# Hybrid decoder layer on one core: the first inverse image of the DeltaNet tiles loaded through ScalarE's queue, one softmax step ahead of the residual, and fill matmuls and a branch product set elsewhere

## The chip, the cores and the metric

The kernel runs on one core of one Trainium2 chip. The metric is the device time of one execution in microseconds, from the runs given for the kernel before: 2868.61 us median of 3 (2867.28 to 2873.4).

## The reference, cut to what matters

One layer of a decoder: 2048 tokens, 1024 features, everything in float32. A combined projection feeds two mixers, whose outputs are gated, added and projected back; a SwiGLU follows.

```python
mod = silu(c) @ ada_w + ada_b
h   = rms_norm(x) * (1 + scale1) + shift1
proj = h @ w_in       # attention q, k, v | DeltaNet q, k, v | beta, decay | out gate | two branch gates
o_attn = sliding_window_attention(q, k, v, sinks)       # window 128, softmax over 128 + 128 keys and a sink
o_dn   = gated_delta_rule(q, k, v, g, beta)             # inverts a unit lower triangular matrix per chunk
merged = sigmoid(gA) * (o_attn @ w_branch[A]) + sigmoid(gB) * (norm(o_dn) * silu(z) @ w_branch[B])
x = x + gate1 * (merged @ w_out)
x = x + gate2 * swiglu(rms_norm(x) * (1 + scale2) + shift2)
```

## The kernel before, in words

**Tiling.** The sequence is cut into 4 blocks of 512 tokens (`for b in range(NB)`), a block into 4 tiles of 128 (t = 0 to 3). A block goes through the convolutions, the token projections, the *mixers*, the branch products and the output products; after each odd block the feed-forward part of two blocks follows. All of it is one program, written out for each engine by hand. The five engines run their own lists in order, and the order of the text is the order of the work. They meet at semaphores only: `wait_ge` holds an engine, and everything behind it in its list, until a count is reached.

**A float32 product** is three TensorE matmuls on 128x512 tiles: the weights are split by ScalarE into a rounded part (`split` at L1074, `w_hi`) and by VectorE into the rest (L1616, `w_lo`), and hi*hi, lo*hi and hi*lo are added. `split_gate(g)` is that split for gate unit g + 2; ScalarE's and VectorE's lists each have one.

**Mixers.** TensorE has 16 gate units of 24 such matmuls each (384 in a block). They wait for little, and serve as filler: `fill(n)` issues the next n of them, between the small products of attention and DeltaNet that need other engines' results. `fill(111 * (t + 1) - left[0])` brings the count to a fixed place after tiles 0 and 1. The attention of tiles 0 and 1 runs while VectorE inverts the blocks of all four tiles at once (`sweeps`, 31 columns). Then two things run together for t = 2, 3: the attention of tile t and the DeltaNet step of tile c = t - 2; then DeltaNet tiles 2 and 3 alone.

**The inverse images.** When the sweeps are done (`inverted`), SyncE writes the inverses of tile 0 to a DRAM image (`first_t`, 4 transfers), ScalarE transposes the inverses (`end_inverse`, L1379), SyncE writes the transposes (`first_u`, 4 transfers, L739), loads image t of tile 0 (`lc_t`, L750), writes the other tiles' inverses (`imaged_t`, L743), waits for `first_u`, loads image u of tile 0 (`lc_u`, L750) and writes the other transposes (`imaged_u`, L747). `tri_loaded` counts the loads; TensorE's `level_x(0)` (L2741) waits for all three of tile 0.

**A DeltaNet step c** on TensorE: `level_x` (x_prod), `level_y` (y_prod), `keys_state` (ks_prod), `level_x2`, `level_u`, `solve`, `delta_products` (kv_prod), and later `turn_delta` (L2800), which transposes the normalised output. VectorE answers with `merge_t` (L2083) after level_y, `residual` (L2091) after keys_state, `merge_u`, `update_state`, `out_mean`, `out_gated` (L2118) and `delta_out` (L2123). Two waits matter here: `keys_state(0)` waits for `t_merged`, that is for `merge_t(0)`, because both use the same PSUM bank; `level_x2(0)` waits for `r_ready`, that is for `residual(0)`.

**An attention tile t**: `turn_attention` (L2494) transposes q and k that VectorE prepared (`prepare(b, t, 0..4)`, whose step 1 waits for a power that GpSimd takes), `score(t, 0)` and `score(t, 1)` (L2699; the second waits for `max_scores(t, 0)` on VectorE, L2048 to L2054), `turn_probs` (L2709, two halves, each waits for ScalarE's `normalise`, L1364), `attend` (L2721, two halves, each waits for VectorE's `split_probs`, L2060).

**The end of the mixers.** ScalarE splits the DeltaNet output (`oD_hi`, L1477) once `delta_out(3)` is done, VectorE takes the rest (`oD_lo`, L2212), and the branch products (L2882, 12 matmuls each) begin: `branch(i, 0)` uses attention's output, `branch(i, 1)` DeltaNet's. `branch(0, 1)` is the first that waits for `oD_lo`:

```python
                    if i == 0:
                        pe.wait_ge(oT_ready.sem, oT_ready.at(b, side + 1))
```

Of the kernel before, what the change touches and what calls it, by code (L numbers as in the profile page):

```python
# [238 lines left out]
def layer_program(nc, x, cond, pos, ada_w, ada_bc, g1, g2, qkg, sinks, a_log, dt_bias, conv_w,  # L239
# [349 lines left out]
    summed = sig("summed", 2 * NT)  # L589
    tri_loaded = [sig(f"tri_loaded{k}", 96) for k in range(2)]  # L590
    vr_loaded, ak_loaded = sig("vr_loaded", 64), sig("ak_loaded", 128)
# [61 lines left out]
    with nc.Block() as block:  # L653
# [3 lines left out]
        def _(sp):  # L657
# [72 lines left out]
            def write_images(b):  # L730

                sp.wait_ge(inverted.sem, inverted.at(b, 1))
                if b == 0:
                    sp.wait_ge(zeroed, 16 * 2 * NT)
                for n in range(NBASE):
                    sp.dma_start(base_blocks(image_t, n)[0:DN_HEADS], inv_c[first_rows(n)[0], :, :]).then_inc(first_t.sem, 16)
                sp.wait_ge(transposed.sem, transposed.at(b, 1))
                for n in range(NBASE):
                    sp.dma_start(base_blocks(image_u, n)[0:DN_HEADS], nt_c[first_rows(n)[0], :, :]).then_inc(first_u.sem, 16)  # L739
                sp.wait_ge(first_t.sem, first_t.at(b, 16 * NBASE))  # L740
                load_image(0, image_t, lc_t)
                for n in range(NBASE):
                    sp.dma_start(base_blocks(image_t, n)[DN_HEADS:NC], inv_c[first_rows(n)[1], :, :]).then_inc(imaged_t.sem, 16)  # L743
                sp.wait_ge(first_u.sem, first_u.at(b, 16 * NBASE))
                load_image(0, image_u, lc_u)
                for n in range(NBASE):
                    sp.dma_start(base_blocks(image_u, n)[DN_HEADS:NC], nt_c[first_rows(n)[1], :, :]).then_inc(imaged_u.sem, 16)  # L747
# [302 lines left out]
        def _(act):  # L1050
# [183 lines left out]
            for b in range(NB):  # L1234
# [154 lines left out]

                def keep_x(t):  # L1390
                    act.wait_ge(x_prod.sem, x_prod.at(b, t + 1))
                    act.activation(block_of(lc_x, 1, 0, BASE), block_of(chain(t), 1, 0, BASE), ACT.Copy)
# [45 lines left out]
                act.wait_ge(at_ssq.sem, at_ssq.at(b, 3))  # L1438
                squares(3)
                for t in (2, 3):  # L1440
                    g, c = 4 + 2 * t, t - 2
# [134 lines left out]
        def _(dve):  # L1576
# [318 lines left out]
            for b in range(NB):  # L1895
# [230 lines left out]
                def split_gate(g):  # L2126

                    split(b, U_GATE + g + 2)

                first = 0  # L2130
                for t, (n0, n1, n2) in enumerate(((4, 5, 8), (4, 6, 4))):
# [21 lines left out]
                    for half in range(2):  # L2153
                        split_probs(t, half)
                    if t == 0:
                        split_gate(g + 2)
                    for step in range(1, 5):
                        prepare(b, t + 1, step)
                    split_gate(g + 3)
                    if t == 0:  # L2160
                        sweeps(first + n0 + n1, n2)
                    first += n0 + n1 + n2
                for t in (2, 3):
# [3 lines left out]
                    if t < NT - 1:  # L2167
                        prepare(b, t + 1, 0)
                        dve.wait_ge(qk_turned.sem, qk_turned.at(b, t + 1))
                        for step in range(1, 5):  # L2170
                            prepare(b, t + 1, step)
                    merge_t(c)
                    residual(c)
                    max_scores(t, 0)
                    if c:
                        out_gated(c - 1)
                    max_scores(t, 1)
# [184 lines left out]
        def _(pe):  # L2362
# [185 lines left out]
            for b in range(NB):  # L2548
# [153 lines left out]

                def turn_probs(t):

                    pe.wait_ge(maxed.sem, maxed.at(b, 2 * t + 2))
                    for g in range(2):
                        pe.wait_ge(probs_ready.sem, probs_ready.at(b, 2 * t + g + 1))
                        for h in range(4):
                            last = pe.transpose(m(g)[:, h, :], sc[:, 4 * g + h, 0:P], ident[:, :])  # L2709
                        last.then_inc(probs_turned.sem, 1)  # L2710

                def attend(t):

                    for g in range(2):
                        pe.wait_ge(probsT_ready.sem, probsT_ready.at(b, 2 * t + g + 1))
                        for part, tile in enumerate((t, t - 1)):
# [12 lines left out]
                def level_x(t):  # L2729
# [5 lines left out]
                    if t == 0 and b < 2:  # L2735
                        pe.wait_ge(ada_read, 8 + 4 * b)
                    pe.wait_ge(tri_loaded[t % 2].sem, tri_loaded[t % 2].at(b, 48 * (t // 2 + 1)))
                    nt, tt = lc_nt[t % 2], lc_t[t % 2]
# [6 lines left out]
                def level_y(t):  # L2745

                    pe.wait_ge(x_ready.sem, x_ready.at(b, t + 1))
                    uu = lc_u[t % 2]
                    for h in range(DN_HEADS):
# [53 lines left out]
                for t in range(2):  # L2803
# [6 lines left out]
                    fill(32)  # L2810
                    turn_probs(t)
                    fill(22 if t == 0 else 30)
                    attend(t)
                    fill(111 * (t + 1) - left[0])
                for t in (2, 3):
# [5 lines left out]
                    score(t, 0)  # L2821
                    fill(6 if c == 0 else 0)
                    keys_state(c)
                    fill(4 if c == 0 else 10)
                    level_x2(c)
# [6 lines left out]
                    solve(c)  # L2832
                    fill(10)
                    turn_probs(t)
                    delta_products(c)
                    fill(2)
                    attend(t)
                    fill(5)
                level_x(2)
# [25 lines left out]
                fill(16 * 24)  # L2865
                turn_delta(3)

# [18 lines left out]

                branch(0, 0)
                branch(1, 0)
                branch(0, 1)
# [131 lines left out]
```

## Time and profile before

| | |
|---|---|
| median of 3 runs | 2868.61 us (2867.28 to 2873.4) |
| profiled execution, span | 2869.9 us, 1.3 us above the median |
| TensorE busy | 2827.2 us, 99% of the span, so idle for 42.7 us |
| VectorE, ScalarE, GpSimd busy | 1815.7, 1238.8, 133.1 us |
| mean granted clock of TensorE | 0.996 |
| stretches of the four mixers after the first turn of attention, each to the first branch products | about 187 to 335, 575 to 723, 1608 to 1759, 1994 to 2142 us |

The profile gives the profiled execution's span, from its first to its last instruction, and no other time for it; sums are made against the 2869.9. Matmuls are pipelined, so TensorE's busy share says only where it had nothing in hand; a row of the timeline shows an instruction's start, its length and, in brackets, the idle time before it with what ended it. A length includes the pipeline's depth: successive 128x512 matmuls start 0.23 us apart although each row shows 0.39 us.

### The profile page before, as it was taken

How to read it: one execution, taken by the hardware profiler on the slowest of the kernel's cores; microseconds unless marked ns; L12 is line 12 of the kernel's file. 1: busy time of each engine (PE TensorE's matmuls, PEld its weight loads, DVE VectorE, ACT ScalarE, POOL GpSimd, SP SyncE). 2: the span in 40 equal slices, each digit the busy share in tenths (PEclk: the TensorE clock that was granted, in tenths of full speed). 3: DMA queues.
4: the chain of work that ended last, by engine and by line, in shares of the span. 5: the costliest groups of instructions: out<-in, count | busy, mean ns of one | idle time of the engine just before them, and what ended most of it. 6: DMA issues, size and time to landing. Idle time of an engine off the chain costs nothing.

```text
span 2869.9 us, 39887 instructions
## 1 busy us (share of the span) xinstructions
PE 2827.2 (99%) x14954; PEld 2329.4 (81%) x14954; DVE 1815.7 (63%) x3122; ACT 1238.8 (43%) x2232; POOL 133.1 (5%) x124
## 2 busy tenths in 40 slices
PE   9999999999999999999999999999999999999999
PEld 6887888977877888888889878788778888888887
DVE  5876566875687666657976666665757622223686
ACT  4554535554544333344445555355444311112343
POOL 0011000010020000000000110000100100000000
PEclk9999999999999999999999999999999999999999
DMA  7443353533448777785433334424343666677743
GB/s 303 158 140 101 129 177 117 189 101 105 161 165 317 294 290 294 291 341 192 136 119 107 120 99 137 148 89 151 81 141 122 223 239 232 242 246 265 298 135 102
DMA packets 222511, 523.51 MB, mean 182 GB/s; under 512 B 43248, under 2 KB 43504, under 8 KB 213360
## 3 DMA queue, kind: packets, MB, share of 16 engines
q1 hardware_dynamic: 173344, 423.40, 44.2%
q10 hardware_dynamic: 48976, 97.56, 9.0%
q8 instruction: 120, 1.97, 0.3%
q14 instruction: 71, 0.58, 0.1%
HBM read 362.03 MB, written 158.86 MB: 182 GB/s over the span
## 4 chain that ended last, share of the span: by engine, by line
PE 85%; DVE 6%; ACT 3%; DMA 2%; DVEq 2%; issue 1%; SPq 1%; POOL 0%; ACTq 0%
PE gb L2457 26%; PE mb L2501 22%; PE gb L2501 19%; PE gb L2882 5%; PE gb L2487 4%; PE mb L2726 2%; PE mb L2699 1%; PE mb L2721 1%; PE mb L2627 1%; ACT sc L1364 1%; DVE tmp_c L2068 1%; DVE w_lo L1616 1%; DVE inv_c L2071 1%; DMA ada_buf<-in_ada_w 1%; DVE a_mx L2052 1%
## 5 line engine op out<-in xcount | busy, mean ns | idle before, releaser
L2457 PE MATMUL gb<-h_hi,w_hi 128*128 128x512 f32 x1024 | 407.6, 398 | 3.9 <-DVE w_lo L1616 3.4
L2457 PE MATMUL gb<-h_lo,w_hi 128*128 128x512 f32 x1024 | 405.7, 396 | 0.0
L2457 PE MATMUL gb<-h_hi,w_lo 128*128 128x512 f32 x1024 | 405.7, 396 | 0.0
L2501 PE MATMUL mb<-t_hi,fw_both 128*128 128x512 f32 x1056 | 349.7, 393 | 9.6 <-DVE t_lo L1794 5.5
L1616 DVE TENSOR_TENSOR w_lo<-w_raw,w_hi 128x1024 fp32r<-128x1024 f32 x216 | 262.7, 1219 | 79.8 <-ACT w_hi L1074 78.9
L1074 ACT ACTIVATE w_hi<-w_raw 128x1024 fp32r<-128x1024 f32 x216 | 228.0, 1055 | 87.9 <-PE gb L2882 40.7
L2501 PEld LDWEIGHTS mb<-t_hi,fw_both 128*128 128x128 f32 x1056 | 199.9, 189 | 54.9 <-DVE t_lo L1794 8.1
L2457 PEld LDWEIGHTS gb<-h_hi,w_hi 128*128 128x128 f32 x1024 | 192.7, 188 | 52.9 <-issue 7.3
L2457 PEld LDWEIGHTS gb<-h_lo,w_hi 128*128 128x128 f32 x1024 | 192.8, 188 | 42.6 <-issue 4.8
L2457 PEld LDWEIGHTS gb<-h_hi,w_lo 128*128 128x128 f32 x1024 | 192.7, 188 | 39.9
L2501 PE MATMUL gb<-td_hi,fw_both 128*128 128x512 f32 x704 | 219.6, 390 | 0.3 <-DVE td_lo L1783 0.2
L2501 PE MATMUL mb<-t_lo,fw_both 128*128 128x512 f32 x528 | 206.9, 392 | 0.0
L1140 ACT ACTIVATE td_hi<-td_raw 128x512 fp32r<-128x512 f32 x154 | 96.5, 627 | 167.1 <-DMA td_raw<-scratch_hid 64.3
L2501 PE MATMUL mb<-td_hi,fw_both 128*128 128x512 f32 x528 | 163.4, 389 | 0.0
L1148 ACT ACTIVATE snap<-mb 128x512 f32<-128x512 f32 x88 | 52.4, 597 | 250.2 <-PE mb L2501 249.5
L2501 PEld LDWEIGHTS gb<-td_hi,fw_both 128*128 128x128 f32 x704 | 132.2, 188 | 28.8 <-issue 1.6
L1845 DVE TENSOR_TENSOR c_sum<-gb,snap 128x512 f32<-128x512 f32 x88 | 60.3, 687 | 148.7 <-PE gb L2501 148.2
L1783 DVE TENSOR_TENSOR td_lo<-td_raw,td_hi 128x512 fp32r<-128x512 f32 x154 | 105.7, 687 | 70.3 <-ACT td_hi L1140 70.0
L2501 PE MATMUL gb<-td_lo,fw_both 128*128 128x512 f32 x352 | 137.0, 389 | 0.0
L2501 PEld LDWEIGHTS mb<-t_lo,fw_both 128*128 128x128 f32 x528 | 99.9, 189 | 20.5
L2501 PE MATMUL gb<-t_hi,fw_both 128*128 128x512 f32 x352 | 115.4, 389 | 0.9 <-DVE t_lo L1798 0.9
L2501 PE MATMUL mb<-h_hi,fw_both 128*128 128x512 f32 x352 | 116.3, 390 | 0.0
(370 smaller groups left out, 5962.1 us busy)
## 6 DMA issues: line engine op xcount, KB each, us to landing
w_raw<-in_wstream SPq DMA_DIRECT2D x216, 512.0 KB, 3.6
scratch_parts<-fw_both ACTq DMA_DIRECT2D x154, 512.0 KB, 4.0
fw_both<-scratch_parts SPq DMA_DIRECT2D x154, 512.0 KB, 4.6
scratch_hid<-spill SPq DMA_DIRECT2D x22, 1792.0 KB, 7.4
td_raw<-scratch_hid SPq DMA_DIRECT2D x154, 256.0 KB, 2.9
ada_buf<-in_ada_w SPq DMA_DIRECT2D x24, 1024.0 KB, 7.7
w_raw<-in_wgate SPq DMA_DIRECT2D x34, 512.0 KB, 8.1
wq<-in_wdown SPq DMA_DIRECT2D x8, 1280.0 KB, 11.0
```

What stands on the lines that cost most here:

```text
L1074: act.activation(w_hi[s][:, :], w_raw[s][:, :], ACT.Copy).then_inc(w_high.sem, 1)
L1140: act.activation(td_hi[step % T_RING][:, :], td_raw[k][:, :], ACT.Copy).then_inc(t_high.sem, 1)
L1148: act.activation(snap[k][i % 2][:, :], bank_of(i, p), ACT.Copy).then_inc(gate_acts.sem, 1)
L1364: last = act.activation(sc[:, h, 0:P], sc[:, h, 0:P], ACT.Copy, scale=a_sm[:, h:h + 1])
L1616: dve.tensor_tensor(w_lo[s][:, :], w_raw[s][:, :], w_hi[s][:, :].bitcast(fp32), ALU.subtract).then_inc(w_ready.sem, 1)
L1783: dve.tensor_tensor(td_lo[k][:, :], td_raw[raw_slot(step)][:, :], td_hi[k][:, :].bitcast(fp32), ALU.subtract).then_inc(t_ready.sem, 1)
L1845: dve.tensor_tensor(c_sum[k][i % 2][:, :], bank_of(i, p), other[i % 2][:, :], ALU.add).then_inc(gate_sums.sem, 1)
L2457: last = pe.matmul(bank(j), w, r, start=(i == 0), stop=(i == n - 1))
L2487: last = pe.matmul(pair(j)[:, t, :], l, w, start=first, stop=final, skip_group_check=True)
L2501: done = pe.matmul(out, w, (lo if part == 1 else hi)[:, tile, :] if tile is not None else (lo if part == 1 else hi), start=(first and part ...
L2726: last = pe.matmul(out[:, h, :], lhs(h), rhs(h), start=True, stop=True)
L2882: last = pe.matmul(bank(j), w, r, start=(k == 0 and part == 0), stop=(k == 3 and part == 2))
```

## The change

1. SyncE no longer waits for `first_u` and no longer loads `lc_u` of tile 0. ScalarE waits for `first_u` after `squares(3)`, and starts that load on its own DMA queue, ahead of `split_gate(8)`. It has its own semaphore, `tri_first`, for which `level_y(0)` waits, while `level_x(0)` waits for the key part and image t alone. ScalarE's `keep_x(0)` now waits for `imaged_t`, since `lc_x` lies where `inv_c` lay.
2. VectorE's list: `split_gate(7)` stands ahead of steps 1 to 4 of `prepare` for tile 2 instead of behind them; for tile 2 `max_scores(2, 0)` stands ahead of `residual(0)`.
3. TensorE's list: fills stand between the halves of `turn_probs` (2, 3 and 2 matmuls for tiles 0, 2 and 3) and of `attend` (2 for tile 1), taken from the fills around them; three fills move from before `keys_state(0)` to behind it. The number of matmuls in a block is the same.
4. `turn_delta(3)` stands behind `branch(0, 0)` instead of ahead of it.

```diff
-                sp.wait_ge(first_u.sem, first_u.at(b, 16 * NBASE))
-                load_image(0, image_u, lc_u)
                 for n in range(NBASE):
                     sp.dma_start(base_blocks(image_u, n)[DN_HEADS:NC], nt_c[first_rows(n)[1], :, :]).then_inc(imaged_u.sem, 16)
...
                 def keep_x(t):
+                    if t == 0:
+                        act.wait_ge(imaged_t.sem, imaged_t.at(b, 16 * NBASE))
                     act.wait_ge(x_prod.sem, x_prod.at(b, t + 1))
...
                 squares(3)
+                act.wait_ge(first_u.sem, first_u.at(b, 16 * NBASE))
+                act.dma_start(lc_u[0][:, :, :], image_u[:, heads_of(0), :]).then_inc(tri_first.sem, 16)
...
                     for half in range(2):
                         split_probs(t, half)
-                    if t == 0:
-                        split_gate(g + 2)
+                    split_gate(g + 2 if t == 0 else g + 3)
                     for step in range(1, 5):
                         prepare(b, t + 1, step)
-                    split_gate(g + 3)
                     if t == 0:
+                        split_gate(g + 3)
                         sweeps(first + n0 + n1, n2)
...
                     merge_t(c)
+                    if c == 0:
+                        max_scores(t, 0)
                     residual(c)
-                    max_scores(t, 0)
                     if c:
+                        max_scores(t, 0)
                         out_gated(c - 1)
...
                     for g in range(2):
+                        if g:
+                            fill(between)
                         pe.wait_ge(probs_ready.sem, probs_ready.at(b, 2 * t + g + 1))
...
-                    pe.wait_ge(tri_loaded[t % 2].sem, tri_loaded[t % 2].at(b, 48 * (t // 2 + 1)))
+                    pe.wait_ge(tri_loaded[t % 2].sem, tri_loaded[t % 2].at(b, (32, 48, 80, 96)[t]))
...
                     pe.wait_ge(x_ready.sem, x_ready.at(b, t + 1))
+                    if t == 0:
+                        pe.wait_ge(tri_first.sem, tri_first.at(b, 16))
...
-                    turn_probs(t)
-                    fill(22 if t == 0 else 30)
-                    attend(t)
+                    turn_probs(t, 2 if t == 0 else 0)
+                    fill(20 if t == 0 else 28)
+                    attend(t, 2 if t else 0)
...
-                    fill(6 if c == 0 else 0)
+                    fill(3 if c == 0 else 0)
                     keys_state(c)
-                    fill(4 if c == 0 else 10)
+                    fill(7 if c == 0 else 10)
...
-                    fill(10)
-                    turn_probs(t)
+                    fill(9)
+                    turn_probs(t, 3 if c == 0 else 2)
                     delta_products(c)
-                    fill(2)
-                    attend(t)
-                    fill(5)
+                    fill(1)
+                    attend(t, 0)
+                    fill(4 if c == 0 else 5)
...
                 fill(16 * 24)
-                turn_delta(3)
...
                 branch(0, 0)
+                turn_delta(3)
                 branch(1, 0)
                 branch(0, 1)
```

How the instructions stand now, at the three places that the prediction speaks of. First VectorE where tile 2 begins, around `split_gate(7)` (the row `w_lo_56`) and `split_gate(8)` (`w_lo_57`). Before:

```order
L2061 TENSOR_TENSOR pT_110<-mb,gtm 128x512
L1874 TENSOR_TENSOR qk<-proj,a_rs 128x640 [waits at_rstd]
...
L1893 TENSOR_TENSOR qk<-rot_c,rot_s 128x10x8
L1616 TENSOR_TENSOR w_lo_56<-w_raw_50,w_hi_53 128x1024 [waits w_high]
L1616 TENSOR_TENSOR w_lo_57<-w_raw_51,w_hi_54 128x1024 [waits w_high]
L2036 COPY sc<-snk 128x8
```

And in the change:

```order
L2064 TENSOR_TENSOR pT_110<-mb,gtm 128x512
L1619 TENSOR_TENSOR w_lo_56<-w_raw_50,w_hi_53 128x1024 [waits w_high]
L1877 TENSOR_TENSOR qk<-proj,a_rs 128x640 [waits at_rstd]
...
L1896 TENSOR_TENSOR qk<-rot_c,rot_s 128x10x8
L1619 TENSOR_TENSOR w_lo_57<-w_raw_51,w_hi_54 128x1024 [waits w_high]
L2039 COPY sc<-snk 128x8
```

The first of the two weight splits moved past the rotation of tile 2's q and k, and each split keeps its wait for ScalarE.

Second, a little later on VectorE, `merge_t(0)` (the rows `lc_t_125` and `lc_u_127`), `residual(0)` (`lc_r`) and `max_scores(2, 0)` (`sc` to `a_mx`). Before:

```order
L2083 COPY lc_t_125<-mb 32x4x32 [waits y_prod]
L2083 COPY lc_u_127<-mb 32x4x32 x2
L2091 SCALAR_TENSOR_TENSOR lc_r<-mb,g_negc,lc_r 128x128 [waits vr_loaded,ks_prod]
L2091 SCALAR_TENSOR_TENSOR lc_r<-mb,g_negc,lc_r 128x128 x3
L2048 COPY_PREDICATED sc<-m_prev,mb 128x2x2x128 [waits own_copied]
L2052 TENSOR_REDUCE a_mx<-sc 128x4
```

And in the change:

```order
L2086 COPY lc_t_125<-mb 32x4x32 [waits y_prod]
L2086 COPY lc_u_127<-mb 32x4x32 x2
L2051 COPY_PREDICATED sc<-m_prev,mb 128x2x2x128 [waits own_copied]
L2055 TENSOR_REDUCE a_mx<-sc 128x4
L2057 TENSOR_SCALAR a_mx<-a_mx 128x4
L2094 SCALAR_TENSOR_TENSOR lc_r<-mb,g_negc,lc_r 128x128 [waits vr_loaded,ks_prod]
```

The maximum of the first score half moved ahead of the residual; what TensorE's `level_x2(0)` waits for now comes last of the three.

Third, TensorE at the end of the mixers, from the last filler to the first product that reads DeltaNet's output. Before:

```order
L2457 MATMUL gb<-h_hi,w_lo_56 128x512
L2800 MATMUL mb<-ident,t_o 128x128 [waits o_ready]
L2800 MATMUL mb<-ident,t_o 128x128 x3
L2882 MATMUL gb<-oA_hi,w_hi_54 128x512 [waits a_evac,oT_ready,w_ready]
...
L2882 MATMUL gb<-oA_hi,w_hi_52 128x512 [waits a_evac,w_ready]
...
L2882 MATMUL gb<-oD_hi,w_hi_54 128x512 [waits a_evac,oT_ready]
```

And in the change:

```order
L2461 MATMUL gb<-h_hi,w_lo_56 128x512
L2891 MATMUL gb<-oA_hi,w_hi_54 128x512 [waits a_evac,oT_ready,w_ready]
...
L2810 MATMUL mb<-ident,t_o 128x128 [waits o_ready]
L2810 MATMUL mb<-ident,t_o 128x128 x3
L2891 MATMUL gb<-oA_hi,w_hi_52 128x512 [waits a_evac,w_ready]
...
L2891 MATMUL gb<-oD_hi,w_hi_54 128x512 [waits a_evac,oT_ready]
```

Between the turn of DeltaNet's last tile and the first product on its output stood 24 matmuls, and now stand 12.

## Rows read from the trace of the kernel before

**Rows 1.** The page: busy time, share of the span and instructions of each engine.

```profile
PE 2827.2 (99%) x14954; PEld 2329.4 (81%) x14954; DVE 1815.7 (63%) x3122; ACT 1238.8 (43%) x2232; POOL 133.1 (5%) x124
```

**Rows 2.** TensorE's waits in the second block's mixers, 560 to 735 us.

```profile
PE mb L2741 <- DMA lc_u<-scratch_u: 1.5, 1, 1.5
PE mb L2699 <- DVE a_mx L2054: 0.9, 1, 0.9
PE mb L2800 <- DVE t_o L2118: 0.8, 1, 0.8
PE gb L2457 <- DVE w_lo L1616: 0.6, 1, 0.6
PE mb L2709 <- ACT sc L1364: 0.5, 1, 0.5
PE mb L2726 <- DVE lc_r L2091: 0.4, 1, 0.4
```

**Rows 3.** Timeline of VectorE, second block: start, length, instruction, idle before it.

```profile
630.72 0.81 DVE L1874 TENSOR_TENSOR qk<-proj,a_rs 128x640 f32<-128x640 f32 x1
...
633.51 2.38 DVE L1616 TENSOR_TENSOR w_lo<-w_raw,w_hi 128x1024 fp32r<-128x1024 f32 x2
...
639.27 0.83 DVE L1874 TENSOR_TENSOR qk<-proj,a_rs 128x640 f32<-128x640 f32 x1 [2.14 <-POOL a_rs L955]
...
642.20 0.28 DVE L2083 COPY lc_t<-mb 32x128 f32<-32x128 f32 x1
...
644.41 1.13 DVE L2091 SCALAR_TENSOR_TENSOR lc_r<-mb,g_negc,lc_r 128x128 f32<-128x128 f32 x4 [1.34 <-PE mb L2726]
645.46 0.73 DVE L2048 COPY_PREDICATED sc<-m_prev,mb 128x512 f32<-128x512 int8 x1
```

**Rows 4.** Timeline of ScalarE, second block: the splits for gate units 9 and 10.

```profile
630.42 1.06 ACT L1074 ACTIVATE w_hi<-w_raw 128x1024 fp32r<-128x1024 f32 x1
...
633.58 1.06 ACT L1074 ACTIVATE w_hi<-w_raw 128x1024 fp32r<-128x1024 f32 x1
```

**Rows 5.** Timeline of SyncE's queue, second block: the four writes of `first_u`.

```profile
630.56 1.60 SPq L739 DMA_DIRECT2D scratch_u<-nt_c  x4
```

**Rows 6.** The chain that ended last, third block: one `first_t` write until it landed.

```profile
1662.07 2.75 DMA scratch_t<-inv_c
```

**Rows 7.** Timeline of TensorE, second block: level_x(0), score(2, 1), turn_probs(2)'s second half, turn_probs(3).

```profile
638.46 0.56 PE L2741 MATMUL mb<-lc_t,lc_nt 32*32 32x32 f32 x16 [1.47 <-DMA lc_u<-scratch_u]
...
647.24 1.16 PE L2699 MATMUL mb<-kT,qT 64*128 64x128 f32 x16 [0.91 <-DVE a_mx L2054]
...
656.06 0.66 PE L2709 MATMUL mb<-ident,sc 128*128 128x128 f32 x4 [0.48 <-ACT sc L1364]
...
679.17 1.34 PE L2709 MATMUL mb<-ident,sc 128*128 128x128 f32 x8
```

**Rows 8.** Timelines of TensorE, ScalarE and VectorE, second block: the mixers' end.

```profile
722.03 0.66 PE L2800 MATMUL mb<-ident,t_o 128*128 128x128 f32 x4 [0.82 <-DVE t_o L2118]
...
723.51 1.92 ACT L1477 ACTIVATE oD_hi<-oT 128x2048 fp32r<-128x2048 f32 x1 [1.46 <-DVE oT L2123]
...
725.46 2.29 DVE L2212 TENSOR_TENSOR oD_lo<-oT,oD_hi 128x2048 fp32r<-128x2048 f32 x1 [1.97 <-ACT oD_hi L1477]
```

**Rows 9.** The chain that ended last, 720 to 731 us: the first three branch products.

```profile
722.69 8.34 PE gb L2882 x36
```

**Rows 10.** Timeline of TensorE, third block: level_x(0) and score(2, 1).

```profile
1671.26 0.56 PE L2741 MATMUL mb<-lc_t,lc_nt 32*32 32x32 f32 x16 [1.77 <-DMA lc_u<-scratch_u]
...
1683.14 1.16 PE L2699 MATMUL mb<-kT,qT 64*128 64x128 f32 x16 [0.91 <-DVE a_mx L2054]
```

**Rows 11.** Busy time by window; the last three columns: granted clock, DMA share, GB/s.

```profile
1675.00:1678.00 3.00, 3.00 (x13) 2.33 (x12) 0.55 (x2) 1.09 (x2) 0.00 (x0) 0.50 0.90 201
...
868.00:869.00 1.00, 1.00 (x4) 0.81 (x3) 0.91 (x2) 0.36 (x1) 0.00 (x0) 0.50 0.00 0
```

**Rows 12.** Timeline of TensorE at the start of the feed-forward part.

```profile
867.29 0.47 PE L2501 MATMUL mb<-t_hi,fw_both 128*128 128x512 f32 x1 [3.18 <-DVE c_sum L1845]
```

More of the change, by code:

```diff
@@ L589, in layer_program @@
     summed = sig("summed", 2 * NT)
-    tri_loaded = [sig(f"tri_loaded{k}", 96) for k in range(2)]
+    tri_loaded = [sig(f"tri_loaded{k}", 80 + 16 * k) for k in range(2)]
+    tri_first = sig("tri_first", 16)
     vr_loaded, ak_loaded = sig("vr_loaded", 64), sig("ak_loaded", 128)
@@ L2701, in score, with turn_probs @@
                     last.then_inc(scores.sem, 1)
-                def turn_probs(t):
+                def turn_probs(t, between):
                     pe.wait_ge(maxed.sem, maxed.at(b, 2 * t + 2))
                     for g in range(2):
+                        if g:
+                            fill(between)
                         pe.wait_ge(probs_ready.sem, probs_ready.at(b, 2 * t + g + 1))
@@ L2710, in turn_probs, with attend @@
                         last.then_inc(probs_turned.sem, 1)
-                def attend(t):
+                def attend(t, between):
                     for g in range(2):
+                        if g:
+                            fill(between)
                         pe.wait_ge(probsT_ready.sem, probsT_ready.at(b, 2 * t + g + 1))
```

## The prediction

> **What bounds the kernel.** I read four views in this order. The page first: TensorE is busy for 2827.2 us [rows 1] of a span of 2869.9, so no change of order can give more than its 42.7 idle us. Then TensorE's waits, cut to the mixers of the second block [rows 2]: six waits, 4.7 us together, and the other three blocks show the same six with nearly the same lengths. Each part of the change aims at one or two of them. So the question is what ends second at each of these waits, and for that I read the timelines of VectorE, ScalarE and SyncE beside TensorE's [rows 3 to 5, 7, 8]. The reader is to see in them that engines work off their lists in order, so that an operation starts when its operands are there *and* all ahead of it is issued. The last view is the granted clock [rows 11]: it is not at full speed everywhere.
>
> The span lies 1.3 us above the median of the runs; I work out a difference from the span and add it to the median, 2868.6. A measurement of this kernel tells about 0.2%, 5.7 us, from no change.
>
> **VectorE from the sweeps to score(2, 1).** Before, VectorE ran steps 1 to 4 of `prepare` for tile 2 from 630.72 to 633.51 (2.8 us), then the two splits, 2.38 us, so 1.2 each. Apart from a wait for GpSimd's power (2.14 us), it had nothing idle until `merge_t(0)` at 642.20, and only then waited, 1.34 us, for TensorE's `keys_state` [rows 3]. So up to 642.20 it was VectorE's list that set the pace, and TensorE's waits of 0.6 (w_lo) and 1.5 us (lc_u) [rows 2] lay beside it.
>
> The change makes this list later, not earlier. `split_gate(7)` now stands first, but its `w_hi` is ready only at 630.42 + 1.06 = 631.5 [rows 4]: 0.8 us idle. Then 1.2 for the split and 2.8 for `prepare`: 635.5. Now `split_gate(8)`. Before it, ScalarE now waits for `first_u`. It gets there at 633.6 [rows 4]; the last of the four writes starts at 630.56 + 3/4 of 1.60 = 631.8 [rows 5], and a write of that kind took 2.75 us to land [rows 6], so 634.5. I take 0.4 us to start the load (a quarter of that 1.60), so `w_hi` runs from 634.9 to 636.0, and VectorE's second split starts at 636.0. Before, it started at 633.51 + 1.2 = 634.7: the list is 1.3 us late. Behind this wait on ScalarE stand the split, `keep_qk(2)` and `keep_x(0)`; the split is the one that someone waits for.
>
> `merge_t(0)` ends at 644.41 - 1.34 + 1.3 = 644.4. `max_scores(2, 0)` follows without a gap: 1.7 us (645.46 to just before TensorE's start at 647.24 [rows 3, 7]), 646.1. Then `residual(0)`, 1.13 us, 647.25. Before, score(2, 1) could have begun 0.8 us after the residual's end (645.54 to 647.24 - 0.91), with `level_x2` and a hand-over between. That gives 648.05 against 647.24: **0.8 us later**. Swapping maximum and residual does remove VectorE's idle 1.34, and it is this that keeps the loss so small. Bounds: if `first_u` has landed when ScalarE comes, only the 0.8 of the first split is left, and score(2, 1) comes 0.3 late; if it lands another 1 us late, 1.8 late.
>
> TensorE has the same matmuls up to this place, so its 0.6 + 1.5 + 0.4 + 0.9 = 3.4 us idle [rows 2] become 4.2. Nearly all of it gathers in one wait, because `level_y(0)` and score(2, 0) come early and then `keys_state(0)` waits for `merge_t(0)`: from about 641 to 644.4, some 3.5 us. Moving three fills behind `keys_state` neither helps nor hurts there. That image u comes by ScalarE's queue I cost at nothing: VectorE's late list hides it. Without that cover TensorE would gain up to the 1.5 us.
>
> **Fill between the halves.** From score(2, 1) on, the softmax on ScalarE and VectorE leads to the second half of `turn_probs(2)`, which TensorE reached 0.48 us too early [rows 7]. That is now 0.8 later, but two more fills (12 instead of 10) are done by then, 2 x 0.23 = 0.46. Net **+0.34 us** a block. For tile 3, `turn_probs` took 1.34 for eight matmuls; four alone take 0.66 with some 0.2 of pipeline, so eight take 1.1, and a wait of 0.24 is hidden there [rows 7]. Two fills cover it: **-0.24 us**. The fills in tiles 0 and 1 move work beside work; TensorE does not wait there in the second block, and I cost them at nothing.
>
> **The turn behind branch(0, 0).** Before: the fills ended at 722.03 - 0.82 = 721.2, the turn began at 722.03, `oD_lo` was done at 725.46 + 2.29 = 727.75, which is 5.72 us after the turn's start, by way of `delta_out`, `oD_hi` (1.92) and `oD_lo` (2.29) [rows 8]. Meanwhile 24 branch matmuls of 8.34 / 36 = 0.232 us kept TensorE busy from 722.69 to 728.25 [rows 9], when it reached `branch(0, 1)`, with half a microsecond to spare. Now: `branch(0, 0)` takes 12 x 0.232 = 2.8, the turn begins at 724.0 without a wait, `oD_lo` is done at 729.75, and only `branch(1, 0)` is left to cover it, which ends at 724.0 + 0.66 + 2.8 = 727.45. `branch(0, 1)` waits 2.3 us and starts at 729.75 instead of 728.25: **+1.5 us** a block. The 0.82 is saved, and a longer wait takes its place. Bounds: the row's lengths hold in all four blocks within 0.05 us, so 1.4 to 1.6.
>
> **Sum without the clock.** 4 x (0.34 - 0.24 + 1.5) = +6.4 us; with the bounds of the first term (-0.16 to 1.34), 4.4 to 10.4.
>
> **The clock.** In the third block, TensorE waited 1.77 us at `level_x(0)`, and soon after the granted clock was 0.50, the lower of its two levels, 1.2 GHz [rows 10, 11]. From `level_x(0)` to score(2, 1) took 11.88 us there, and 8.78 in the second block [rows 7, 10], where a wait of 1.47 brought no fall: 3.1 us for a fall. After a wait of 3.18 us in the feed-forward part it fell too [rows 11, 12]. The new wait of some 3.5 us is longer than both. So I take a fall in each block at the third block's price. One is paid already, three are new: 3 x 3.1 = **+9.3 us**. Bounds: all falls gone, -3.1; a fall at the other new wait too (below). In all +15.7: 2884.3, rounded to **2884**.
>
> **Rivals.**
> - *The clock holds.* The new waits stay like the second block's. Then +6.4, or +3.3 if the third block's fall goes with its cause: 2872 to 2875. For it: three of four blocks bore 0.6 and 1.3 to 1.5 us close together. Against: one wait is now more than twice as long. Chance 0.22.
> - *Both new waits cost the clock.* `branch(0, 1)`'s 2.3 us lies between the 1.77 and the 3.18 that did. What follows is all full-width matmuls, and I take half the price, 1.6 us a block: 4 x 1.6 on top, 2891. Chance 0.15. [...]
> - *Faster: VectorE's list is not the limit.* If `merge_t(0)` ended before about 641, 2 us ahead of before, all of 3.4 + 0.5 + 0.24 us would go: -16.6 in four blocks, +6.0 for the turn, -3.1 for the fall: 2855. From a gain of 1.5 us a block on it outweighs the turn. For it: nothing but the wish that the split finds its `w_hi` ready; against: the order of the list and the 631.5. Chance 0.06.
> - *No difference:* what the mixers lose is made up where the next part waits anyway (norm, first feed-forward products): 2869. Against: those parts begin with the mixers' own outputs, so they start as late as these come. Chance 0.07.
>
> **The numbers.** The forecast has 0.50, its own range 2878 to 2889. Low 2870 takes in the first rival, high 2892 the second. Faster 0.06; within 0.2% 0.20 (the fourth rival and over half of the first); slower 0.74.
>
> **What would show it.** In the profile after: TensorE's wait for `lc_u` gone, one wait for `lc_t` (`merge_t`) of about 3.5 us in each block; score(2, 1) some 0.8 us later after the sweeps' end; ScalarE's `w_hi` for unit 10 about 1.3 us later; at the end a wait of 2.3 us for `oD_lo` in place of 0.8 for `t_o`; granted clock 0.5 for some microseconds behind the first of them in each block. I am wrong if `keys_state(0)` waits under 2 us, if `branch(0, 1)` does not wait, or if the clock stays whole.

## The result, and the profile after

| | before | after |
|---|---|---|
| median of 17 runs each, us | 2871.18 (2867.28 to 2876.77) | 2877.65 (2873.67 to 2881.39) |
| span of the profiled execution, us | 2869.9 | 2879.6 |
| mean granted clock of TensorE in it | 0.996 | 0.994 |

The ratio is 1.0021, with a 95% interval from 1.0014 to 1.0028: slower by 6.5 us where +15.4 was forecast. (With 17 runs the median of before lies 2.6 us above that of the first three; differences are taken to the medians of this table.)

TensorE's instructions are the same in number; its busy time is 6.9 us longer [rows 1], at the lower mean clock of the table. The page's first part, of after:

```profile
PE 2834.1 (98%) x14954; PEld 2334.1 (81%) x14954; DVE 1816.8 (63%) x3122; ACT 1239.4 (43%) x2232; POOL 133.3 (5%) x124
```

TensorE's waits over the whole span of after (waiting operation, what ended the wait, us in total, times, longest):

```profile
PE mb L2734 <- DVE lc_u L2086: 9.9, 4, 2.7
PE gb L2891 <- DVE oD_lo L2216: 9.3, 4, 2.3
...
PE mb L2760 <- ACT lc_x L1394: 2.1, 4, 0.7
```

Read it against [rows 2]: the waits for `lc_u` by DMA, for the maximum, for the softmax and for `t_o` are gone. One wait per block stands in the place of the first ones, at `keys_state` (L2734) for `merge_t` (L2086), and one at `branch(0, 1)` for `oD_lo` (L2216), four times 2.3 us. That is the picture the prediction drew, the first wait shorter (2.2 to 2.7 us, not 3.5). A smaller one, 0.7 us at most, stands ahead of it at `level_y` (L2760), for ScalarE's `keep_x`. VectorE and ScalarE around it, second block of after:

```profile
631.92 1.23 DVE L1619 TENSOR_TENSOR w_lo<-w_raw,w_hi 128x1024 fp32r<-128x1024 f32 x1 [0.68 <-ACT w_hi L1073]
...
635.88 1.22 DVE L1619 TENSOR_TENSOR w_lo<-w_raw,w_hi 128x1024 fp32r<-128x1024 f32 x1
...
640.47 0.82 DVE L1877 TENSOR_TENSOR qk<-proj,a_rs 128x640 f32<-128x640 f32 x1 [2.15 <-POOL a_rs L954]
...
643.40 0.28 DVE L2086 COPY lc_t<-mb 32x128 f32<-32x128 f32 x1
```

```profile
633.88 0.74 ACT L1289 ACTIVATE at_sq<-proj 128x640 f32<-128x640 f32 x1
634.15 0.33 ACTq L1442 DMA_DIRECT2D lc_u<-scratch_u  x1
634.58 1.06 ACT L1073 ACTIVATE w_hi<-w_raw 128x1024 fp32r<-128x1024 f32 x1
```

The first split waits 0.68 us for its `w_hi`, as forecast (0.8). The second begins without a wait: ScalarE's `w_hi` of unit 10 follows its squares with no idle time, so `first_u` had landed when ScalarE came to it.

To add up the blocks I count from TensorE's first turn of attention in each. The table gives the starts, read from TensorE's timeline, of score(2, 1), of the turn of attention for tile 3, and of the first product with `oD`, in us for blocks 1 to 4:

| | score(2, 1) | turn of tile 3 | first product with oD |
|---|---|---|---|
| before | 73.06, 72.76, 75.80, 72.48 | 88.75, 88.46, 91.50, 88.17 | 153.91, 153.62, 156.65, 153.32 |
| after | 74.19, 74.14, 73.96, 75.23 | 89.42, 89.38, 89.19, 90.51 | 155.80, 155.77, 155.58, 156.89 |

From the turn of tile 3 to the product with `oD` it takes 1.23 us more in every block; from score(2, 1) to that turn 0.4 to 0.5 less. What varies is the stretch up to score(2, 1), and there the granted clock decides. The next rows give the busy time by window, the third column from the end being the clock, first for the third block of before, then for the second block of after:

```profile
1673.00:1675.00 2.00, 2.00 (x36) 1.94 (x36) 1.80 (x8) 0.00 (x0) 0.00 (x0) 0.55 0.66 216
1675.00:1677.00 2.00, 2.00 (x11) 1.58 (x10) 0.55 (x2) 1.09 (x2) 0.00 (x0) 0.50 0.90 175
1677.00:1679.00 2.00, 2.00 (x7) 1.61 (x7) 0.00 (x0) 0.00 (x0) 0.00 (x0) 0.50 0.85 279
1679.00:1681.00 2.00, 2.00 (x11) 1.68 (x10) 0.69 (x3) 0.00 (x0) 0.00 (x0) 0.74 0.88 358
```

```profile
643.00:645.00 2.00, 0.57 (x3) 0.60 (x4) 1.87 (x6) 0.00 (x0) 0.00 (x0) 0.71 0.77 161
645.00:647.00 2.00, 2.00 (x9) 1.90 (x9) 1.35 (x4) 0.00 (x0) 0.00 (x0) 0.50 1.02 405
647.00:649.00 2.00, 2.00 (x14) 1.39 (x13) 0.63 (x3) 0.00 (x0) 0.00 (x0) 0.93 0.50 205
```

A fall to 0.50 (1.2 GHz) stands behind the wait at `keys_state` in all four blocks of after, as forecast, but in three of them it is half as long as the third block's of before; only the fourth block has the long kind. Behind `branch(0, 1)` the clock fell in blocks 3 and 4 (0.50 from 1768 to 1770, for one). The four marks at `oD` add up to +6.5 us. From there to the next block's first turn, or to the end, it is 4.6 us more: 1.7 and 1.6 behind those two branches, 1.3 in the first feed-forward part, where the second of two falls is the longer one and not the first, and 0.1. The opening, whose code is the same, came out 1.6 us shorter; the sum is the difference of the spans, 9.6 to 9.7.

### The profile page after: what moved, and what is told of

Its sections match the earlier page's. It is cut to its first block, busy times and chain, and to the rows that moved or that the text cites. A ratio compares the mean times of both kernels' runs of the same rounds, so it can differ in the third digit from the quotient of the medians.

```text
span 2879.6 us, 39895 instructions
## 1 busy us (share of the span) xinstructions
PE 2834.1 (98%) x14954; PEld 2334.1 (81%) x14954; DVE 1816.8 (63%) x3122; ACT 1239.4 (43%) x2232; POOL 133.3 (5%) x124
## 4 chain that ended last, share of the span: by engine, by line
PE 87%; DVE 6%; DVEq 2%; DMA 1%; ACT 1%; issue 1%; POOL 0%; SPq 0%; ACTq 0%
PE gb L2461 28%; PE mb L2505 22%; PE gb L2505 19%; PE gb L2891 5%; PE gb L2491 4%; PE mb L2734 2%; PE mb L2703 1%; PE mb L2729 1%; PE mb L2631 1%; DVE w_lo L1619 1%; DVE tmp_c L2071 1%; DVE inv_c L2074 1%; DMA ada_buf<-in_ada_w 1%; PE mb L2802 1%; PE mb L2803 0%
```

## The experiments

Each kernel ran beside the kernel before on the same chip, in groups of four; ratios are to that kernel.

**Theory A:** each part costs what its lengths say, and the clock little. **Theory B, the rival, as forecast:** the new waits' falls of the clock are the larger part. Each expectation says what the two would make of that kernel.

### The turn: undone, and alone

```
                 fill(16 * 24)
+                turn_delta(3)
...
                 branch(0, 0)
-                turn_delta(3)
                 branch(1, 0)
```

> The changed kernel with the turn of tile 3 ahead of branch(0, 0) again. Theory A (the turn's part costs what its lengths say, 1.2 to 1.5 us a block, and the rest of the change is near nothing): TensorE's wait of 2.3 us for oD_lo is gone, a wait of about 0.8 us for t_o is back, the first product with oD starts 1.5 us earlier in each block, and the time falls by 5 to 7 us, to 2871 to 2873, about that of the kernel before. Theory B (the clock is what costs: falls behind both new waits, some 2 to 3 us each): with one of two waits gone only the falls at branch(0, 1) go, and the time stays 4 to 6 us above the kernel before.

Measured: 2868.24 us against 2873.84, ratio 0.9978 (0.9968 to 0.9988). Without its turn the change is a gain of 5.6 us. Theory B is refuted; theory A had the direction, but only half of the 12 us by which the changed kernel fell (1.0021 to 0.9978). The mean clock rose with it, 0.9969 over its runs against 0.9948. The opposite edit, in the kernel before:

> The kernel before with this one part alone: the turn of tile 3 behind branch(0, 0). Theory A: a wait of 2.3 us for oD_lo at branch(0, 1) in each block, 4 x 1.5 = 6 us, 2877, so nearly the whole difference of the change. Theory B: the turn gives less than half of it (under 3 us), and the rest comes from the wait at keys_state. A third way: the wait also costs the clock in every block, 1.6 us each on top, 2883.

Measured: 2883.73 us, ratio 1.0027 (1.0016 to 1.0039), +9.9 us by the medians and +7.8 by the ratio. So the turn alone costs as much as the whole change or more; by theory A it would be +6, by the third way +12, and it lies between. Its waits are the forecast ones (total, times, longest):

```profile
PE gb L2881 <- DVE oD_lo L2212: 9.3, 4, 2.3
```

From the turn of tile 3 to the product with `oD` it takes 66.64 us in all four blocks, where it took 65.16: 1.5 us late, as forecast; on top, the clock fell behind it in two of the four blocks.

### The rest: its two halves

```
-                    fill(10)
-                    turn_probs(t)
-                    fill(2)
+                    fill(9)
+                    turn_probs(t, 3 if c == 0 else 2)
...
+                    fill(1)
```

For tiles 0 and 1 the fill stands inside `turn_probs` and `attend` as in the change.

> The kernel before with the fill between the halves alone. Theory A (each part has the price of its lengths): 0.48 us a block gained at turn_probs(2), 0.24 at tile 3, 2.9 us in all, ratio 0.999; score(2, 1) at the same mark as before, the next turn of tile 3 about 0.46 us nearer to it. Theory B (the rest of the gain of the changed kernel without its turn, some 5.6 us, is the clock, which this fill keeps up): the whole 5 us, with a mean granted clock about 0.001 above that of before. A gain of nothing would say that the halves were not what TensorE waited for.

Measured: 2871.21 against 2874.91, ratio 0.9989 (0.9980 to 0.9998). The interval also holds the 5 us of theory B, but the mean clock is not 0.001 higher (0.9958 against 0.9956), and the gain lies where theory A has it: from score(2, 1) to the turn of tile 3 it takes 15.2 us in all four blocks, as in after (15.7 before). Then what is left of the change without fill and turn, that is the load, the splits, the maximum and the three fills behind `keys_state`:

> The changed kernel without the turn and without the fill between the halves: only the load of image u, VectorE's two splits and the maximum ahead of the residual stand. Theory A: score(2, 1) within 0.3 us of before where the clock holds, so a ratio between 0.999 and 1.001; the waits for w_lo and lc_u give way to one of 2.7 us at keys_state. Theory B: these parts give some 3 us, because the falls of the clock come later or more seldom: ratio 0.999 or less with a mean clock above that of before. As forecast by me (every wait of that length costs 3.1 us): 9 us slower, 1.003.

Measured: 2873.92, ratio 1.0001 (0.9992 to 1.0010), at a mean clock like that of before (0.9955 against 0.9956). Nothing, where I had forecast 9 us and more. And this although the waits at `keys_state` were as long as in after,

```profile
PE mb L2730 <- DVE lc_u L2086: 9.9, 4, 2.6
```

and the clock fell behind them in all four blocks of its profile (score(2, 1) at 74.65, 74.35, 74.20, 74.07), in the second:

```profile
647.00:649.00 2.00, 2.00 (x7) 1.50 (x5) 1.07 (x4) 0.00 (x0) 0.00 (x0) 0.50 1.01 399
```

That is the step at which the forecast failed, told below.

### What a fall costs, and whether the wait's length decides

The kernel with the turn undone gives the price, since its blocks 1 and 3 have a fall at `keys_state` and 2 and 4 none, behind waits that are alike. TensorE there, block 2 and block 3 (start, length, instruction, idle before it):

```profile
642.70 1.13 PE L2734 MATMUL mb<-state,qkv 128*128 128x128 f32 x8 [2.67 <-DVE lc_u L2086]
...
1674.70 1.53 PE L2734 MATMUL mb<-state,qkv 128*128 128x128 f32 x8 [2.54 <-DVE lc_u L2086]
```

Windows behind them, the clock 1.00 after the longer wait and below 0.6 after the shorter:

```profile
643.00:645.00 2.00, 2.00 (x14) 1.78 (x13) 1.85 (x7) 0.00 (x0) 0.00 (x0) 1.00 0.97 345
...
1675.00:1677.00 2.00, 2.00 (x11) 1.81 (x10) 1.79 (x6) 0.00 (x0) 0.00 (x0) 0.57 0.99 359
```

score(2, 1) comes at 74.16, 72.81, 74.04, 72.56: 1.4 us for a fall. So the wait does not bring the fall for certain, and the longer of two waits need not be the one that does. Dividing the wait differently:

```
-                    fill(3 if c == 0 else 0)
+                    fill(10 if c == 0 else 0)
                     keys_state(c)
-                    fill(7 if c == 0 else 10)
+                    fill(0 if c == 0 else 10)
```

> The changed kernel with all ten fills ahead of keys_state(0) and none behind it: the same matmuls, but the wait at keys_state shrinks from 2.7 to about 1.1 us, and level_x2 waits some 1.5 us for the residual. Theory A (a fall costs here only what keys_state's eight matmuls take longer at the lower clock, 1 us, because VectorE sets the pace behind them): score(2, 1) 0.5 to 1 us earlier if the clock holds, 2874 to 2876, and the same 2878 if the fall comes all the same. Theory B (a fall costs 3.1 us as forecast): with the falls gone 2866 to 2868.

Measured: 2884.49, ratio 1.0031 (1.0021 to 1.0041): 0.0010 or some 3 us above the changed kernel's ratio, and neither theory. The wait was cut in two (0.6 to 1.1 us, then 1.6), here in the second block:

```profile
PE mb L2734 <- DVE lc_r L2094: 1.6, 1, 1.6
PE mb L2734 <- DVE lc_u L2086: 1.1, 1, 1.1
```

and yet the clock fell in all four blocks, later, and in two of them for longer. score(2, 1) did come early (72.66, 73.33, 72.50, 72.83), but from there to the turn of tile 3 the blocks took 16.55, 17.60, 16.52 and 19.30 us instead of 15.24. So a short fall cost 1.3 us there too, the longer ones 2.4 and 4.1; with the short ones (blocks 1 and 3) that turn came 0.2 us earlier than in after. It is the longer falls that fit the loss: the mean clock over the runs is 0.9929, against 0.9948 in those of the changed kernel. Two shorter waits close together brought a fall as often as the one of the changed kernel, in four of four blocks; why for longer is not shown.

### VectorE's list, part by part

```
-                    split_gate(g)
+                    if t == NT - 1:
+                        split_gate(g)
                     sink_column()
                     if t < NT - 1:
                         prepare(b, t + 1, 0)
+                        split_gate(g)
```

> The changed kernel with VectorE's split of the weights of unit 10 (1.22 us) moved behind the first step of prepare for tile 3, where VectorE waits 2.15 us for GpSimd's power. If VectorE's list sets the pace up to score(2, 1) (theory A, as forecast): merge_t ends 1.2 us earlier after the sweeps, TensorE's wait at keys_state falls from 2.7 to 1.5 us, score(2, 1) comes 1.2 us earlier, 4.8 us in all, 2873. If something else ends second (theory B: the image's load or ScalarE's keep of x): VectorE waits longer ahead of merge_t and the time stays at 2878. If the fall of the clock behind a wait of over 2 us is dear, it goes too, and the gain is 8 us or more.

Measured: 2875.38, ratio 1.0007 (0.9998 to 1.0016), 4 us under the changed kernel by the ratios. Little of that is the list: with the same split in the gap and the turn undone (a kernel told below), score(2, 1) stands at 72.58 and 72.35 in the two blocks without a fall, 0.2 us before the 72.81 and 72.56 of the kernel with the turn undone alone. The mean clock rose as well, 0.9958 over the runs against 0.9948 in those of the changed kernel. And a fall need not cost anything: in the second block here the clock fell earlier than in the others, beside VectorE's list,

```profile
640.00:642.00 2.00, 2.00 (x20) 1.77 (x17) 1.85 (x5) 0.00 (x0) 0.00 (x0) 0.53 0.72 174
642.00:644.00 2.00, 1.83 (x6) 1.03 (x5) 1.87 (x8) 1.08 (x2) 0.00 (x0) 0.62 0.64 211
```

and score(2, 1) came at 72.58 all the same, as it does with the turn undone, the split in the gap and no fall. The 1.2 us were not to be had, because the gap is not free. GpSimd's power, in after and then, with VectorE's split beside it, in the kernel with the turn undone and the split in the gap:

```profile
638.41 1.96 POOL L954 TENSOR_TENSOR a_rs<-a_ss,minus_half 128x10 f32<-128x10 f32 x1 [15.37 <-DVE a_ss L1873]
```

```profile
635.13 1.22 DVE L1619 TENSOR_TENSOR w_lo<-w_raw,w_hi 128x1024 fp32r<-128x1024 f32 x1
...
635.30 2.86 POOL L954 TENSOR_TENSOR a_rs<-a_ss,minus_half 128x10 f32<-128x10 f32 x1 [14.22 <-DVE a_ss L1873]
```

The same operation took 2.86 us instead of 1.96, in every block of the four kernels with this edit, so VectorE still waited 1.92 us behind its split. The Trainium skill (SBUF — State Buffer, "Who interferes with whom") says that a VectorE instruction with two SBUF inputs and a GpSimd instruction that reads SBUF contend, and that the one which starts later is held up. The trace agrees: GpSimd's starts 0.17 us behind the split of 1.22 and takes 0.90 longer.

The load, the maximum and the split of unit 9 were each undone in the changed kernel; the three fills behind `keys_state` were not undone by themselves. The load:

> The changed kernel with the load of image u back on SyncE's queue, behind the load of image t and its other writes. Theory A (VectorE's list is the limit up to score(2, 1), so this load is hidden either way): a wait of some 1.5 us for lc_u at level_x(0) is back, the one at keys_state is that much shorter, score(2, 1) stays where it is, ratio to before as the changed kernel's, 1.001 to 1.003. Theory B (the load by ScalarE is a gain of its own): 1.5 us a block lost, 1.004.

Measured: 2879.71, ratio 1.0020 (1.0011 to 1.0029), as the changed kernel: theory A. The wait only moved, second block:

```profile
PE mb L2746 <- DMA lc_u<-scratch_u: 1.7, 1, 1.7
```

Behind it the clock fell in blocks 2 and 4, for as long as in the third block of before, in the second:

```profile
643.00:645.00 2.00, 2.00 (x27) 1.94 (x22) 1.78 (x5) 0.00 (x0) 0.00 (x0) 0.50 0.60 165
...
647.00:649.00 2.00, 2.00 (x10) 1.90 (x10) 1.14 (x4) 0.00 (x0) 0.00 (x0) 0.50 0.94 368
```

score(2, 1) stood at 74.32 and 73.99 there, and at 72.63 and 72.48 in the blocks without a fall: some 1.6 us, not 3.1.

The maximum:

> The changed kernel with tile 2's first maximum behind the residual again. Theory A: VectorE then idles through keys_state (some 1.2 us, as in the kernel before), and the maximum ends that much later; score(2, 1) comes 1.1 to 1.3 us later in each block, 5 us, ratio 1.004. Theory B (score(2, 1) waits for the residual and level_x2 alone): nothing lost, 1.002.

Measured: 2880.67, ratio 1.0029 (1.0018 to 1.0040); the interval holds both. VectorE's timeline has its idle time back ahead of the residual:

```profile
648.58 1.12 DVE L2094 SCALAR_TENSOR_TENSOR lc_r<-mb,g_negc,lc_r 128x128 f32<-128x128 f32 x4 [1.31 <-PE mb L2732]
649.62 0.73 DVE L2051 COPY_PREDICATED sc<-m_prev,mb 128x512 f32<-128x512 int8 x1
```

and in the second block, where the clock held, score(2, 1) stood at 73.52, 0.7 later than with the maximum first (72.81, turn undone); the prediction's sentence on the swap is right, though the 1.3 of idle time is not all of it lost. And the split of unit 9:

> The changed kernel with VectorE's split of unit 9 behind the four steps of prepare for tile 2 again. Theory A (the 0.7 us that VectorE waits there for w_hi are lost to its list): score(2, 1) 0.7 us earlier in each block where the clock is alike, 2.8 us in all, ratio 1.001, while TensorE waits some 0.6 us for w_lo again. Theory B (that wait for w_lo costs as much as the list gains): ratio 1.002 as the changed kernel.

Measured: 2875.72, ratio 1.0014 (1.0006 to 1.0023). Between the two, and not told apart by the time. The timeline tells more: most of the 0.68 us of waiting moved to the next split, whose `w_hi` is then late.

```profile
634.98 1.22 DVE L1619 TENSOR_TENSOR w_lo<-w_raw,w_hi 128x1024 fp32r<-128x1024 f32 x1
636.73 1.22 DVE L1619 TENSOR_TENSOR w_lo<-w_raw,w_hi 128x1024 fp32r<-128x1024 f32 x1 [0.53 <-ACT w_hi L1073]
```

In that block, without a fall, score(2, 1) stands at 72.65, so 0.2 us earlier (72.81) and not 0.7.

### A faster version, and the turn in it

The kernel with the turn undone and the split in the gap:

> The changed kernel with the turn of tile 3 ahead of branch(0, 0) again and VectorE's split of unit 10 in the gap of prepare for tile 3. Both gains were seen alone: if they add up (the one lies in the stretch up to score(2, 1), the other at the end of the block), it stands 5.6 + 4.5 = 10 us under the kernel before, ratio 0.9965. If the end of the block holds back what the middle gains, it stands where the first of them stood, 0.998.

Measured: 2867.88 against 2874.91, ratio 0.9975 (0.9966 to 0.9985): the gap added next to nothing, for the reason above. What still held VectorE back lay on ScalarE, which idled ahead of `end_inverse` and split unit 9 only behind it:

```profile
626.91 2.06 ACT L1378 ACTIVATE nt_c<-inv_c 64x1024 f32<-64x1024 f32 x1 [5.16 <-DVE inv_c L2074]
628.86 1.06 ACT L1073 ACTIVATE w_hi<-w_raw 128x1024 fp32r<-128x1024 f32 x1
```

So that split goes ahead of it:

```
                     if t == 1:
+                        split_gate(g + 3)
                         end_inverse()
-                    split_gate(g + 3)
+                    else:
+                        split_gate(g + 3)
```

> The same, and ScalarE's split of unit 9 ahead of its wait for the end of the sweeps, where it idles 5 us, so that VectorE's split behind the softmax no longer waits 0.7 us for it. If VectorE's list is the limit still, score(2, 1) comes 0.7 us earlier again, ratio 0.9955; if ScalarE's turned image or level_y ends second there, no more than the kernel without it.

Measured: 2860.99, ratio 0.9955 (0.9942 to 0.9969), the forecast number: 13 us under the kernel before, 19 under the changed one by the ratios. score(2, 1) stands at 71.67, 71.81, 71.48, 71.55, and the clock fell nowhere in the mixers. TensorE's waits over the span:

```profile
PE mb L2738 <- DVE lc_u L2088: 4.2, 4, 1.2
...
PE mb L2764 <- ACT lc_x L1394: 3.7, 4, 1.1
PE mb L2814 <- DVE t_o L2123: 3.1, 4, 0.8
```

Its wait at `keys_state` is down to 1.2 us. In this kernel the turn's price can be had by itself:

> The fastest kernel so far (split of unit 10 in the gap, ScalarE's split of unit 9 early), with the turn behind branch(0, 0) again. There the granted clock falls nowhere in the mixers, so this shows what the turn costs by itself. By lengths alone 1.46 us a block, 5.9 us: ratio 0.9955 + 0.0020 = 0.9975, at the same clock. If the wait of 2.3 us at branch(0, 1) brings a fall in most blocks, 1.6 us each on top: up to 12 us, 0.9995 or so, with half-clock stretches some 156 us after the start of each block's mixers and the mean clock about 0.001 to 0.002 lower.

Measured: 2871.80 against 2873.04, ratio 0.9995 (0.9987 to 1.0004): 0.0040 or 11 us lost. The product with `oD` starts 1.47, 1.44 and 1.47 us later in blocks 1, 3 and 4, and 3.06 in block 2, where 1.58 of it stand at score(2, 1) already, behind a fall. TensorE's waits at `keys_state` were 1.3 to 1.6 us here. Behind `branch(0, 1)` the clock fell once in this profile (third block, from 1762), which made that stretch 1.7 us longer.

```profile
1762.00:1764.00 2.00, 2.00 (x7) 1.56 (x6) 0.19 (x1) 0.05 (x1) 0.00 (x0) 0.53 0.45 82
1764.00:1766.00 2.00, 2.00 (x7) 1.57 (x6) 0.24 (x1) 0.18 (x1) 0.00 (x0) 0.62 0.46 180
```

## Why the prediction was wrong

The sign, the places of the two new waits and the lengths of fill and turn were right; the size was wrong by the clock's term.

**VectorE's list: +0.8 us a block forecast, about nothing measured.** In the second block `merge_t(0)` starts 643.40 - 574.91 = 68.49 us after the block's first turn, before 642.20 - 574.48 = 67.72 [rows 3]: 0.8 us late, not 1.3. ScalarE did not wait for `first_u`, so my lower bound (0.3) was the case. Behind it the swap gained as much again: with the turn undone and no fall, score(2, 1) stands at 72.81 in the second block and 72.56 in the fourth, before at 72.76 and 72.48.

**Fill between the halves: right.** -0.46 and -0.22 us a block (0.46 and 0.24 forecast), 2.7 us in all; by itself it gave 3.2 by the ratio, with an interval that holds this.

**The turn: the lengths right, the clock behind it missed.** +1.45 us in each block, 5.8 in all. But the time it cost was 8 us by the ratio of the turn alone, 11 in the fastest kernel, 12 between the changed kernel and that without its turn (1.0021 less 0.9978; that one's profile also has two falls fewer at `keys_state`, and why the turn should bear on those is not shown). In the eight profiles with the turn behind `branch(0, 0)` the clock fell at `branch(0, 1)` in 15 of 32 blocks, in the six with the turn ahead of it in none of 24. A fall there makes the stretch to the next part 1.7 us longer (231.88 us in the third block of after, 230.22 without one), so I estimate 4 x 15/32 x 1.7 = 3.2 us on top, 9.0 in all, which lies within the three. The rival "both new waits cost the clock" had this price, 1.6 us, but for every block and on top of the wrong term below.

**The clock at `keys_state`: +9.3 us forecast; this is the step that failed.** "I take a fall in each block at the third block's price. One is paid already, three are new." The falls came: in all four blocks of after, and of the kernel with the rest alone. The price was wrong. The third block's 3.1 us belonged to a fall of the long kind (0.50 and near it from 1673 to 1681); a short one, such as from 644 to 648, costs 1.4 here, and a long one 2.7 (75.23 in the fourth block, against 72.56 with the turn undone). Nor does its length alone set the price: with the load back two falls of the long kind cost some 1.6. With 1.4 and 2.7, one fall of 3.1 before stands against 3 x 1.4 + 2.7 = 6.9 in after: +3.8 in these two profiles. Over many runs it is less, since "one is paid already" was too few: one profile does not give the rate. In those of the kernel before, of the turn alone and of the fill alone, whose order is the same up to score(2, 1), the clock fell between `level_x(0)` and shortly behind score(2, 1) in 5 of 12 blocks, four of them ahead of it and three of these long. The kernel before had a mean clock of 0.9956 to 0.9959 in its runs beside the experiments, the one with the rest alone 0.9955, and their times are alike.

**The sum in the place of +15.7:** 4 x (0.0 - 0.46 - 0.22 + 1.45) = +3.1 by lengths, and the mean clock, 0.9948 in the runs of after against those 0.9956 to 0.9959, is 0.0008 to 0.0011 lower. Over 202 runs of the 14 kernels, taken apart by kernel, a run whose mean clock was 0.001 lower took 1.7 us longer: an estimate of +1.4 to +1.9. Together 4.5 to 5, where 6.5 was measured with an interval from 4 to 8. The parts as measured by their ratios say the same: -3.2 for the fill, +0.3 for the rest, +8 to +12 for the turn.

**The rivals.** "The clock holds" gave 2872 to 2875, 3.3 to 6.4 us more, and is nearest in size, but not by its reason: the clock fell. Its +6.4, the forecast's own sum without the clock, meets the measured 6.5 by luck: 0.8 us a block of it, VectorE's list, did not come, and falls of the clock stand in its place. "VectorE's list is not the limit" is refuted by the load put back, which cost nothing, and by the fastest kernel, in which, against the one it was made from, only a split became earlier, VectorE's list with it, and score(2, 1) by 0.8 us (71.81 against 72.58 in the second block).

The Trainium skill (TensorE: Matmul & The Clock Gate, "HAM oscillation — how this bites in real kernels") tells of a matmul kernel whose bursts each wait some 3 to 5 us for a transfer, and whose every next burst starts throttled. No run here has such a row of waits. The single waits at `keys_state` are shorter, and the runs show a fall behind some of them: with the turn undone, with and without the split in the gap, the clock fell behind four of the eight (1.9 to 2.5 us) and held behind the other four (1.9 to 2.7 us, the one of 2.67 among them).

**What stays open:** why the same wait brings a fall in one block and none in the next, why it is sometimes of the long kind, and what the turn costs beyond the estimated 9.0. No run here settles it.

## What to carry to other kernels

When a wait is moved, price the clock by several falls in several profiles, each with its length, and ask beside what it will lie: beside VectorE's list a short one cost nothing once and 1.4 us elsewhere, among the branch products, where TensorE sets the pace, 1.7. A producer's chain of four hand-overs (turn, `delta_out`, `oD_hi`, `oD_lo`) should start as early as it can; here 12 matmuls placed ahead of it hid a wait of 0.8 us and opened one of 2.3. And where several waits are moved at once, undo each alone: here a gain of 6 us and a loss of some 8 to 12 were hidden in a result of +6.5.

## What the hardware showed unexpectedly

- The length of a wait did not tell whether the clock fell: two waits of 0.6 to 1.1 and 1.6 us close together had falls behind them in four of four blocks, single waits at `keys_state` of 2.45 and 2.54 us had one and those of 2.67 and 2.74 in the same execution none, and waits of at most 1.2 us none in four. One of 1.05 us at `level_y`, with the split in the gap, had one.
- A short fall of the clock cost between nothing (beside VectorE's list, with the split in the gap, second block) and 1.7 us (among the branch products).
- A gap in which VectorE waits for GpSimd is no free place for VectorE's two-input work: GpSimd's power of 128x10 took 2.86 us instead of 1.96 beside a split of 1.22 us, and of 1.2 us moved there 0.2 were gained.
